# Output projection by halves of its input rows, with the pool halves of four tiles ahead of the value up-projection

**Profiler page.** How to read it: one execution, slowest core, us unless ns; L and a number is a source line. 1 busy time by engine, 2 the same in 40 slices (tenths; PEclk the granted TensorE clock), 3 DMA queues, 4 the chain that set the end, 5 groups by cost and what they waited for, 6 DMA issues and landing times.

```text
span 398.6 us, 6336 instructions; the slowest of 8 cores (388.1 to 398.6 us)
## 1 busy us (share of the span) xinstructions
PE 316.0 (79%) x2415; PEld 235.3 (59%) x2415; DVE 230.8 (58%) x425; ACT 174.7 (44%) x364; POOL 102.5 (26%) x96
## 2 busy tenths in 40 slices
PE   2649976897797666489999999967988989769970
PEld 0125544565567453267678689854776867568960
DVE  2058427525898785743334577553678686855543
ACT  3056222555595584541122226264656565514420
POOL 2043304121400000220220026000868687600000
PEclk9999995676989898659999999996999999969995
DMA  7999999816584357621110134481000000004306
GB/s 174 300 258 233 258 221 301 295 54 178 174 92 79 106 185 271 163 71 26 54 53 4 50 103 110 115 209 55 0 2 0 0 2 0 0 2 105 107 1 106
DMA packets 41390, 45.04 MB, mean 113 GB/s; under 512 B 5200, under 2 KB 31952, under 8 KB 41104
## 3 DMA queue, kind: packets, MB, share of 16 engines
q1 hardware_dynamic: 40720, 40.71, 38.2%
q0 software_dynamic: 640, 3.93, 4.0%
HBM read 42.20 MB, written 2.43 MB: 112 GB/s over the span
## 4 chain that ended last, share of the span: by engine, by line
PE 53%; DVE 18%; DMA 10%; ACT 8%; issue 7%; POOL 1%; SPq 1%; DVEq 0%; ACTq 0%; POOLq 0%
PE bank L170 9%; PE bank L171 7%; PE bank L172 7%; DMA x_raw<-in_x_t 6%; PE bank L1691 5%; DVE rden L1204 3%; DMA ada<-in_ada_w 2%; DVE macc L1130 2%; PE bank L1402 2%; DMA w_raw<-in_ada_w 2%; PE bank L1561 2%; DVE x_lo L940 2%; PE bank L1417 2%; ACT k_stack L715 2%; PE bank L1684 2%
## 5 line engine op out<-in xcount | busy, mean ns | idle before, releaser
L645 POOL TENSOR_TENSOR dacc<-dacc,p_raw 128x512 f32<-128x512 f32 (+2 forms) x36 | 47.7, 1326 | 12.0 <-ACT p_hi L823 8.7
L1197 DVE TENSOR_TENSOR p_lo<-p_raw,p_hi 128x512 fp32r<-128x512 f32 (+2 forms) x40 | 34.5, 875 | 19.0 <-ACT p_hi L823 18.7
L574 POOL TENSOR_TENSOR x_sq<-x_raw 128x512 f32<-128x512 f32 x20 | 23.9, 1208 | 74.0 <-DMA x_raw<-in_x_t 44.8
L940 DVE TENSOR_TENSOR x_lo<-x_raw,x_hi 128x512 fp32r<-128x512 f32 x32 | 28.1, 887 | 24.4 <-ACT x_hi L654 24.2
L1049 DVE TENSOR_TENSOR w_lo<-w_raw,w_hi 128x1024 fp32r<-128x1024 f32 (+1 forms) x22 | 26.7, 1214 | 20.7 <-ACT w_hi L731 20.6
L170 PE MATMUL bank<-h_hi,w_hi 128*128 128x258 f32 x112 | 33.6, 300 | 1.5 <-DVE w_lo L1049 1.4
L822 ACT ACTIVATE p_raw<-bank 128x512 f32<-128x512 f32 (+2 forms) x40 | 21.8, 545 | 25.6 <-PE bank L1684 25.5
L171 PE MATMUL bank<-h_lo,w_hi 128*128 128x258 f32 x112 | 32.1, 287 | 0.0
L172 PE MATMUL bank<-h_hi,w_lo 128*128 128x258 f32 x112 | 32.1, 287 | 0.0
L1130 DVE TENSOR_TENSOR macc<-macc,bank 128x512 f32<-128x512 f32 (+2 forms) x36 | 22.1, 613 | 17.2 <-PE bank L1563 14.2
L654 ACT ACTIVATE x_hi<-x_raw 128x512 fp32r<-128x512 f32 x32 | 19.9, 623 | 26.6 <-DMA x_raw<-in_x_t 26.3
(11 more groups left out here) (295 smaller groups left out, 835.0 us busy)
## 6 DMA issues: line engine op xcount, KB each, us to landing
ada<-in_ada_w SPq DMA_DIRECT2D x16, 512.0 KB, 8.2
x_raw<-in_x_t SPq DMA_DIRECT2D x32, 256.0 KB, 8.5
w_raw<-in_w_own SPq DMA_DIRECT2D x14, 512.0 KB, 4.6
w_raw<-in_ada_w SPq DMA_DIRECT2D x8, 512.0 KB, 4.8
w_raw<-in_w_out SPq DMA_DIRECT2D x8, 512.0 KB, 4.5
x_own<-in_x_own SPq DMA_DIRECT2D x1, 2048.0 KB, 17.2
out_y<-y_out SPq DMA_DIRECT2D x4, 258.0 KB, 6.0
out_ckv<-ckv POOLq DMA_DIRECT2D x1, 1024.0 KB, 11.3
```

The lines of the kernel that those rows point to most:

```text
L574: pool.tensor_tensor(x_sq[e % SQ_SLOTS][:], raw[:], raw[:], ALU.mult).then_inc(x_sq_pool, 1)
L645: pool.tensor_tensor(dacc[:, j, :, c0:], dacc[:, j, :, c0:], unit_view(p_raw[u % 3], u), ALU.add).then_inc(den_added, 1)
L940: dve.tensor_tensor(x_lo[e % HL_SLOTS][:], x_raw[e % X_SLOTS][:], x_hi[e % HL_SLOTS][:].bitcast(F32), ALU.subtract).then_inc(x_lo_ready, 1)
L1197: dve.tensor_tensor(p_lo[n % 3][:, 0:size], p_raw[n % 3][:, 0:size], p_hi[n % 3][:, 0:size].bitcast(F32), ALU.subtract).then_inc(p_lo_read ...
```

**Starting point.**

| what | value |
| --- | --- |
| time, median of 3 runs | 401.09 us (400.23 to 404.03) |
| profiled execution, span of the slowest core | 398.6 us (cores 388.1 to 398.6) |
| PE busy, DVE busy, ACT busy, POOL busy | 79%, 58%, 44%, 26% of the span |
| chain that ended last | PE 53%, DVE 18%, DMA 10%, ACT 8%, issue 7% |
| 350 to 360 us | 45 matmuls, PE busy 7.56 us, granted clock 0.66 |
| 370 to 380 us (output projection) | 81 matmuls, PE busy 10.00 us, granted clock 1.00 |

**Reference program.**

```python
z = einsum('btd,de->bte', h, w_in)       # q latent | kv latent | rotary key | g_att | u | g_pool
att = attn_prompt(...)                   # softmax over the latent keys, then w_uv per head
y = einsum('btgc,gcd->btgd', pooled, w_pool) + b_pool
pool = y.reshape(b, t, D_POOL) * pool_scale
mixed = concatenate([att * silu(g_att), pool * silu(g_pool)], axis=-1)   # 512 + 512 rows
x = x + gate[:, None, :] * einsum('bte,ed->btd', mixed, w_out)           # 1024 x 1024
y_out = rmsnorm(x, final_norm_w)
```

**Modification.** The output weights are loaded as eight tiles of 512 input rows by 256 output columns in place of eight of 1,024 by 128: po0 to po3 for the pool rows, ao0 to ao3 for the attention rows. The output tiles leave the ring and stay in banks 3 to 6, where a pool half opens the sum and an attention half closes it. The pool halves po0 and po1 (four output tiles, 48 matmuls) stand ahead of uv. Part slots for these tiles and uv are three, in the order 1, 0, 2. The residual load stands ahead of po1 in the load order, where it stood ahead of out1. The split of uv follows ("mt", 3) in MIDDLE. The parts of the gated pool output are made after score 1, where they were made after the last score. The semaphores bh_step, coef_step, page_step and zs_ready become one, small_step.

```diff
-           + [f"ga{g}" for g in range(NG)] + [f"gp{g}" for g in range(NG)] + ["uv"] + [f"out{c}" for c in range(KC)])
+           + [f"ga{g}" for g in range(NG)] + [f"gp{g}" for g in range(NG)] + ["po0", "po1", "uv", "ao0", "ao1", "po2", "ao2", "po3", "ao3"])
...
-    return items + [("uv", p) for p in range(H // 2)] + [("out", c) for c in range(KC)]
+    items += [("po", 0), ("po", 1)] + [("uv", p) for p in range(H // 2)]
+    for i in range(KC // 2):
+        items += ([("po", i)] if i >= 2 else []) + [("ao", i), ("out", 2 * i), ("out", 2 * i + 1)]
+    return items
...
-SPLIT_AFTER = {LAST_ITEM[SPLITS[i - PART_SLOTS]]: i for i in range(PART_SLOTS, len(SPLITS))}
+TAIL = SPLITS.index("po0")
+
+
+def part_slot(i):
+
+    return i % 2 if i < TAIL else (1, 0, 2)[(i - TAIL) % 3]
+
+
+def slot_before(i):
+
+    return next((k for k in range(i - 1, -1, -1) if part_slot(k) == part_slot(i)), None)
+
+
+SPLIT_AFTER = {LAST_ITEM[SPLITS[slot_before(i)]]: i for i in range(PART_SLOTS, len(SPLITS)) if slot_before(i) is not None}
+SPLIT_AFTER[("mt", 3)] = SPLITS.index("uv")
+SPLIT_AFTER[("uv", 1)] = SPLIT_AFTER.pop(("po", 1))
+SPLIT_AFTER[("out", 1)] = SPLIT_AFTER.pop(("ao", 0))
+SPLIT_AFTER[("out", 3)] = SPLIT_AFTER.pop(("ao", 1))
...
+    w_hi.append(k("w_hi2", [P, 1024], F32R))
+    w_lo.append(k("w_lo2", [P, 1024], F32R))
...
+    def half_wait(item):
+
+        return (half_done, item[1] + 1) if item[0] == "po" else (tile_done, 2 * item[1] + 2)
+
+    def out_bank(c):
+        return B[3 + c % 4]
...
             for e in range(5, len(ENTRIES)):
-                if ENTRIES[e] == "out1":
+                if ENTRIES[e] == "po1":
...
                 act.wait_ge(w_in[e % RAW_SLOTS], 16 * (e // RAW_SLOTS + 1))
-                if i >= PART_SLOTS:
-                    act.wait_ge(ring_done, RING[LAST_ITEM[SPLITS[i - PART_SLOTS]]] + 1)
-                act.activation(w_hi[i % PART_SLOTS][:, 0:width], w_raw[e % RAW_SLOTS][:, 0:width], ACT.Copy).then_inc(w_hi_ready, 1)
+                before = slot_before(i)
+                if before is not None and LAST_ITEM[SPLITS[before]] in RING:
+                    act.wait_ge(ring_done, RING[LAST_ITEM[SPLITS[before]]] + 1)
+                elif before is not None:
+                    act.wait_ge(*half_wait(LAST_ITEM[SPLITS[before]]))
+                elif name == "uv":
+                    act.wait_ge(s_scored, 2)
+                act.activation(w_hi[part_slot(i)][:, 0:width], w_raw[e % RAW_SLOTS][:, 0:width], ACT.Copy).then_inc(w_hi_ready, 1)
...
-                if item == ("score", NU - 1):
-
-                    act.wait_ge(scored, NU)
-                    act.activation(m_hi[:, NG:, :], gp[:], ACT.Copy).then_inc(m_hi_ready, 1)
+                if item == ("score", 1):
+                    act.activation(mp_hi[:], gp[:], ACT.Copy).then_inc(m_hi_ready, 1)
...
-                if kind == "out":
-                    project(item, f"out{n}", [m_hi, m_lo])
-                    if n:
-                        square_sum(n - 1)
+                if kind in ("po", "ao"):
+                    split_wait(pe, f"{kind}{n}")
+                    name, cols = split_slot(f"{kind}{n}"), (mp_hi, mp_lo) if kind == "po" else (m_hi, m_lo)
+                    if item == ("po", 0):
+                        pe.wait_ge(m_ready, 1)
+                        pe.wait_ge(exp_done, NU)
+                        pe.wait_ge(o_raw_ready, QJ - 1)
+                    for tile in (2 * n, 2 * n + 1):
+                        if kind == "po" and n >= 2:
+                            pe.wait_ge(tile_read, tile - 3)
+                        for c in range(NG):
+                            if item == ("ao", 0) and tile == 0:
+                                pe.wait_ge(m_ready, c + 2)
+                            at = slice(c * 2 * P + tile % 2 * P, c * 2 * P + (tile % 2 + 1) * P)
+                            last = mm3(pe, out_bank(tile)[:, 0:T], [x[:, at] for x in name], [x[:, c, :] for x in cols],
+                                       kind == "po" and c == 0, kind == "ao" and c == NG - 1)
+                        if kind == "ao" and tile == 2 * n:
+                            last.then_inc(tile_done, 1)
+                            if tile:
+                                square_sum(tile - 1)
+                    if kind == "po":
+                        last.then_inc(half_done, 1)
+                    else:
+                        last.then_inc(tile_done, 1)
+                        square_sum(2 * n)
```

More of the change, by code:

```diff
@@ L140 @@
 LAST = last_schedule()
-ON_RING = {"q", "q_sum", "nope", "rope", "abs", "vt", "uo", "uh", "ga", "gp", "y", "gate_turn", "mt", "mr", "fin", "uv", "out"}
+ON_RING = {"q", "q_sum", "nope", "rope", "abs", "vt", "uo", "uh", "ga", "gp", "y", "gate_turn", "mt", "mr", "fin", "uv"}
 RING = {item: i for i, item in enumerate(x for x in QUERIES + MIDDLE + LAST if x[0] in ON_RING)}
@@ L146 @@
 LAST_USE.update({(k, g): f"{k}{g}" for k in ("ga", "gp") for g in range(NG)})
-LAST_USE.update({("out", c): f"out{c}" for c in range(KC)})
+LAST_USE.update({(k, i): f"{k}{i}" for k in ("po", "ao") for i in range(KC // 2)})
 LAST_ITEM = {name: item for item, name in LAST_USE.items()}
-SPLIT_AFTER = {LAST_ITEM[SPLITS[i - PART_SLOTS]]: i for i in range(PART_SLOTS, len(SPLITS))}
+TAIL = SPLITS.index("po0")
[8 more added lines that the diff above has]
+SPLIT_AFTER[("out", 3)] = SPLIT_AFTER.pop(("ao", 1))
 SPLIT_AFTER[("gate", KC - 1)] = SPLIT_AFTER.pop(LAST_ITEM[SPLITS[SPLITS.index("u0") - PART_SLOTS]])
@@ L285, in build @@
     k = Map(nc, ckt_at, crt_at)
+    w_hi.append(k("w_hi2", [P, 1024], F32R))
+    w_lo.append(k("w_lo2", [P, 1024], F32R))
+    k = Map(nc, ckt_at, crt_at)
     xo_sq = [k(f"xo_sq{i}", [P, TH]) for i in range(2)]
@@ L324, in build @@
     k = Map(nc, query_at, ckv_at)
-    m_hi, m_lo = k("m_hi", [P, KC, T], F32R), k("m_lo", [P, KC, T], F32R)
+    m_hi, m_lo = k("m_hi", [P, NG, T], F32R), k("m_lo", [P, NG, T], F32R)
     k = Map(nc, v_at, h_at)
@@ L336, in build @@
     x_res = k("x_res", [P, KC, T])
+    mp_hi, mp_lo = k("mp_hi", [P, NG, T], F32R), k("mp_lo", [P, NG, T], F32R)
     B = [nc.alloc_psum_tensor(f"bank{i}", [P, 512], F32) for i in range(8)]
@@ L351, in build @@
     cache_in, xres_in, out_done, latents_out, sample_out, u_out = sem("cache_in"), sem("xres_in"), sem("out_done"), sem("latents_out"), sem("sample_out"), sem("u_out")
-    filled, c_ready, ada_used, mod_kept, mod_turned, coef_step, coef_ready = (
-        sem("filled"), sem("c_ready"), sem("ada_used"), sem("mod_kept"), sem("mod_turned"), sem("coef_step"),
+    filled, c_ready, ada_used, mod_kept, mod_turned, coef_ready = (
+        sem("filled"), sem("c_ready"), sem("ada_used"), sem("mod_kept"), sem("mod_turned"),
         sem("coef_ready"))
@@ L359, in build @@
         sem("xo_scaled"))
-    bh_step, bh_ready, bh_summed, zbh_ready = sem("bh_step"), sem("bh_ready"), sem("bh_summed"), sem("zbh_ready")
+    small_step, bh_ready, bh_summed, zbh_ready = sem("small_step"), sem("bh_ready"), sem("bh_summed"), sem("zbh_ready")
     h_hi_ready, h_ready, halo_hi_ready, halo_ready = sem("h_hi_ready"), sem("h_ready"), sem("halo_hi_ready"), sem("halo_ready")
@@ L371, in build @@
         sem("kr_kept"), sem("k_stacked"))
-    zs_squared, zs_sd, zs_ready, ckv_s_ready, ckv_wide_ready, kr_s_rot, kr_s_ready = (
-        sem("zs_squared"), sem("zs_sd"), sem("zs_ready"), sem("ckv_s_ready"), sem("ckv_wide_ready"), sem("kr_s_rot"), sem("kr_s_ready"))
+    zs_squared, zs_sd, ckv_s_ready, ckv_wide_ready, kr_s_rot, kr_s_ready = (
+        sem("zs_squared"), sem("zs_sd"), sem("ckv_s_ready"), sem("ckv_wide_ready"), sem("kr_s_rot"), sem("kr_s_ready"))
     w_hi_ready, w_ready, w_ready_pool, gate_used = sem("w_hi_ready"), sem("w_ready"), sem("w_ready_pool"), sem("gate_used")
@@ L389, in build @@
     gates_ready = sem("gates_ready")
-    page_step, page_ready, new_done, new_kept, piece_turned, piece_kept, s_scored, peak_ready, peak_turned, s_negm_ready = (
-        sem("page_step"), sem("page_ready"), sem("new_done"), sem("new_kept"), sem("piece_turned"), sem("piece_kept"), sem("s_scored"),
+    page_ready, new_done, new_kept, piece_turned, piece_kept, s_scored, peak_ready, peak_turned, s_negm_ready = (
+        sem("page_ready"), sem("new_done"), sem("new_kept"), sem("piece_turned"), sem("piece_kept"), sem("s_scored"),
         sem("peak_ready"), sem("peak_turned"), sem("s_negm_ready"))
@@ L400, in build @@
         sem("o_raw_ready"), sem("o_hi_ready"), sem("o_ready"))
+    half_done, tile_done, tile_read = sem("half_done"), sem("tile_done"), sem("tile_read")
     m_hi_ready, m_ready, y_squared, y_summed, y_sd, rstd_y_ready, y_out_ready = (
@@ L418, in entry_source @@
             return ada_cols[:, int(n), 2 * D:], None
-        if kind == "out":
-            return wo_cols[:, :, int(n) * P:(int(n) + 1) * P], KC
+        if kind in ("po", "ao"):
+            rows = slice(NG, KC) if kind == "po" else slice(0, NG)
```

(45 more changed lines are left out.)

**Effect.** New time over old: 1.0115, so slower.

The changed kernel takes 405.75 us (median of 4 runs, 404.76 to 407.87) against 401.98 us for the kernel before in the same comparison (4 runs, 400.23 to 404.03). The comparison of the runs gives a ratio of 1.0115, 95% interval 1.0077 to 1.0154, that is 4.6 us slower (3.1 to 6.2); the quotient of the two medians is 1.0094. The profiled execution of the changed kernel spans 406.1 us on its slowest core, core 6 (396.7 to 406.1 over the eight).

What follows compares the result with a forecast made beforehand. The prediction took the serial middle-stage chain to the first score as the main cost, outweighing the end's gain: 401.1 + 7.5 + 0.8 - 2.5, about 407 us, range 401.5 to 410.5.

Steps and rivals of the forecast that it cites:

- The wait for po1: End of the middle stage: po1, loaded behind the 1 MB residual load, lands late and ScalarE stands 3.5 to 4.4 us.
- uv's split in the middle: Middle stage, ahead of y_pool: VectorE waits for uv's high part behind both SiLUs, then makes its low part: 1.05 plus 1.23 us.
- The two in series, 7 to 8 us: Middle stage: po1's wait and uv's split move y_pool from 266.77 to near 274.7, with a serial chain to the first score.
- The pool gate's parts at score 1: Scores, as their pipeline fills: the pool gate's early split adds about 0.8 us.
- The idle time is filled: Around the last reciprocal, 346.7 to 352.4 us: 48 pool-half matmuls take 5.9 us and fit where the matmul engine idled.
- The end gains 2.5 us: Output projection: 25 fewer matmuls left, about 3 us gained, less up to 1 if the clock falls; 2.5 in the sum.
- The other side: If po1 lands by 264 and uv's split finds slack, the middle costs 1.5 us, the end wins 3: 399.5 us.

**Why the prediction was right.**

The main cause of the slower time is the middle stage, ahead of the first score, and not the output projection that the change reorders. From the last gate read to the first score's exponential the changed kernel takes 21.19 us where the kernel before took 14.16 us (medians of eight cores). With the residual loads put behind the loads of po1 and uv, and uv's split into high and low part moved behind the last score, the stage took 15.00 us and the kernel 400.52 us, 5.2 us less than the changed kernel and level with the kernel before (ratio 0.9954 to 1.0010). The stage loses its time at two places, each shown by moving it away alone: a weight tile that lands too late (3.0 us off the stage) and a weight split that stands ahead of the pooling mixer (3.4 us off).

Point by point:

- **The wait for po1.** The prediction had ScalarE stand 3.5 to 4.4 us for a weight tile loaded behind 1 MB. The median cost was 2.60 us (1.30 to 4.85 over the cores): the right wait, over-sized, because it took the longest landing of the kernel before (10.4 us) for po1's, which took 7.2 to 10.8 us (median 8.5). It took po1's late issue from its rows without saying what makes it late: SyncE stands 5.4 us for a result of TensorE before it issues the residual load, and po1 behind it. So po1 is issued 5.7 us ahead of the last gate read; with the residual loads behind it, 11.3 us ahead, and its landing was hardly shorter (5.5 to 9.2 us, median 7.7). By these numbers SyncE's wait is the larger part of the lateness and the 1 MB in front the smaller, but no run moved one without the other. With the residual loads moved back alone the whole cost was gone (2.99 us off the stage, 404.21 us), and with that load order alone put into the kernel before it appeared there (3.15 us on the stage, 404.61 against 401.58 us).
- **uv's split in the middle.** The prediction had VectorE wait for uv's high part behind the SiLUs and then make the low part ahead of y_pool. It cost 3.68 us (SiLU to y_pool 0.46 to 4.14 us, the same on all cores), and it was gone when the split was moved away alone.
- **The two in series, 7 to 8 us.** The stage lost 7.03 us by the medians and 6.8 us by the averages of the eight cores. y_pool, which the prediction had 7.9 us later, was 6.28 us later by the medians (2.60 + 3.68) and 6.5 us by the averages. The rest, which the prediction put at nothing, lies between y_pool and the first exponential and comes with the clock: on every core two pool-mixing matmuls took 1.20 us behind idle time of TensorE, at a granted clock of 0.50, where they took 0.67 us at 1.00. So that 7 to 8 us was met is in part luck: an over-sized wait made up for a loss that was left out.
- **The pool gate's parts at score 1.** Estimated at 0.8 us, measured 0.96 us in the scores. VectorE makes the low part of the gated pool output in 1.82 us between two softmax low parts (core 0), TensorE waits 0.67 us for the second of them, and from the sixth score unit on everything is 0.96 us later than before. The same 0.95 to 1.0 us stood in every variant that kept this part there and did not touch the scores otherwise; it was not moved alone.
- **The idle time is filled.** 48 matmuls estimated at 5.9 us took 6.0 us, where 5.68 us had been idle, and did not hold back the value up-projection: it starts 5.65 us behind the start of the last reciprocal on all cores of both kernels.
- **The end gains 2.5 us.** That was 3 us less a fall of the clock. It gained 1.76 us (40.08 to 38.32 us). The chain of mixing steps grew by 1.08 us, where the prediction had 1.7, with one weight split in front and one between its second and third step, and the output projection behind it got 2.84 us shorter. At the chain's end 135 output matmuls were left, as the prediction had it; the kernel before had 168 left 1.7 us behind its own chain's end, where the prediction counted about 160. The term that was mis-sized is the clock: the prediction allowed it up to 1 us, and seven of eight cores fell to the lower clock after about 3 us of idle time. The core that did not fall took 22.78 us where the seven took 24.06 to 24.57, so about 1.6 us; on that core the end gained 3.4 us. The clock fell in the kernel before too (0.73 of full from the last reciprocal to the last mixed part), but there it was back at 1.00 for the whole output projection, where TensorE is busy almost throughout (25.24 of 27.30 us) and where the changed kernel has 0.88 (slowest cores).
- **The other side.** A po1 in time and slack around uv's split, giving 399.5 us, did not come about in the changed kernel. The variant that makes both true by construction took 400.52 us.

The sum of the stages is +6.2 us by the medians of the cores (7.03 + 0.96 - 1.76) and +5.8 us by their averages, in one profiled execution of each kernel; the timed difference is 4.6 us (3.1 to 6.2). Over the executions on record (4 of the changed kernel, 33 of the kernel before) the median core of an execution takes 400.2 against 395.5 us on average, 4.8 us more, and the slowest core 4.5 us more. So the two profiled executions lie somewhat further apart than the average ones; that the slowest core loses less than the others is not the reason. The prediction's sum was +5.8 us, and it gave 72% to a kernel slower by over 1%: the ratio of 1.0115 lies just above that line, and its interval reaches below it.

The filled idle time is worth so little because it was paid for three times: 0.96 us in the scores for the early parts, 1.08 us in the mixing chain for splits that must now be done there, and about 1.6 us for the clock, since the pool half that used to cover the mixing chain had been spent earlier. At the end of that chain the changed kernel has made 57 of its 192 output matmuls and the kernel before 15 to 18. That is a lead of about 40, or 4.9 us at 0.123 us each; less 1.08 and 1.6 us, 2.2 us would be left, an estimate, where 1.76 us were measured.

**What to carry to other kernels.**

When work is pulled forward, its operands must be loaded and prepared earlier too: list for each moved tile what stands ahead of it in the load queue and on each in-order engine, and price those places first. Look too at what the issuing engine itself waits for ahead of a load: whatever stands behind that wait in its program is issued late. Here one load order was worth 3 us and the place of one 2.3 us weight split between nothing (behind the last score) and almost 5 us (ahead of a reciprocal in the score loop). Filler work that is moved out of one gap opens another: ask what covered the gap that it came from, and whether TensorE's clock survives it.

**What the runs showed of the hardware.**

The same w_lo subtraction (128 x 1024, both inputs in SBUF) took 1.22 to 1.23 us where GpSimd was idle, 1.45 to 1.47 us after the last score, where GpSimd was busy for 0.3 of it, and 1.98 to 1.99 us in the score loop, where GpSimd was busy for 0.9 of it; so on all eight cores. The Trainium skill, "SBUF — State Buffer", section "Who interferes with whom", says that a VectorE instruction with two SBUF inputs contends with a GpSimd instruction that reads SBUF. The trace agrees with that in direction; no run here separates it from other causes.

Behind the same idle time on TensorE (2.12 to 2.14 us, a few matmuls, then up to 0.81 us) the granted clock fell on seven cores and stayed at 1.00 on the eighth. A single core's clock is no evidence of what a gap costs: the end of the changed kernel was 36.66 us on core 3 and 37.94 to 38.45 us on the others.
